# Attention weights turned in 32x32 blocks by VectorE and through device memory, instead of by TensorE

## What was changed

- The inverse row sum is applied by ScalarE to the exponentials themselves (`inverse`), so the diagonal, its matmul and the multiply of the result go.
- VectorE transposes 32x32 blocks of the 128x1024 tile (`turn`), SyncE writes the result to a scratch of 512 KB in device memory and reads it back with four transfers, one for each group of 32 partitions (`spread`), so that the blocks lie where whole transposes would have put them. `values` reads them with a stride.
- `values` of a head stands with `logits` two heads later. The last one stands behind unit `mo` 3.
- `cprev` writes to the two banks that the transposes used, and no longer waits for the small bank. The tokens' own input is loaded again into its first place and earlier in the list, and the four new tokens' keys are copied aside for that (`k_s`). Two small mLSTM steps change their PSUM banks.

```diff
@@ -183,20 +183,23 @@
     for g in range(HF):
         at = 6 + 3 * g
         put(slots[at], ("logits", g))
-        between = [("values", g - 1)] if g else []
         if slots[at + 1] == ("mv", 1, 0):
-            put(slots[at + 1], ("cprev", 0), ("turn", g), *between)
-        else:
-            put(slots[at + 1], *between, ("turn", g))
+            put(slots[at], ("cprev", 0))
+        if g > 1:
+            put(slots[at], ("values", g - 2))
+        put(slots[at + 1], ("inverse", g))
         if g + 2 < HF:
             put(slots[at + 1], ("kpart", g + 2))
+        put(slots[at + 2], ("turn", g))
+        if g + 2 < HF:
             put(slots[at + 2], ("klow", g + 2))
-    put(slots[6 + 3 * HF], ("values", HF - 1))
-    put(slots[-1], ("own", 0))
+        put(slots[at + 2], ("spread", g))
+    put(slots[6 + 3 * HF], ("values", HF - 2))
+    put(("mo", 3), ("values", HF - 1), ("late", 0))
+    put(slots[4 + 3 * HF], ("own", 0))
     put(("mo", 0), ("cprev", 1))
     put(("mo", 1), ("mturn", 0))
     put(("mo", 2), ("mscores", 0))
-    put(("mo", 3), ("late", 0))
     put(("ga", 0), ("mweights", 0))
     put(("ga", 2), ("mvalues", 0))
     put_at(("ga", 3), 4, ("mvalues", 1))
...
@@ -330,9 +331,10 @@
         lf_all = at("lf_all", mxz_at, [HF, 1])
         mx = take("mx", [P, 2])
         nb = take("nb", [P, 2])
-        ry = take("ry", [P, P])
         yt = take("yt", [P, P])
-        r_diag = take("r_diag", [P, P])
+        k_s = take("k_s", [P, WC, DS])
+        kT_s = take("kT_s", [P, HM, DS])
+        lgT = take("lgT", [P, SEQ])
         p_sum = take("p_sum", [P, 2])
         p_inv = take("p_inv", [P, 2])
         unread = take("unread", [P, 2])
...
@@ -683,10 +684,24 @@
                     else:
                         sp.dma_start(kB[at_1].bitcast(F32), kB[at_0].bitcast(F32)).then_inc(kB_in, 16)
                         sp.dma_start(kB_own[at_1, i // 2, 0:P].bitcast(F32), kB_own[at_0, i // 2, 0:P].bitcast(F32)).then_inc(kB_in, 16)
+                elif kind == "turn":
+
+                    sp.wait_ge(blocks_turned, i + 1)
+                    if i:
+                        sp.wait_ge(pT_in, 64 * i)
+                    sp.dma_start(o["blocks"], lgT[:]).then_inc(blocks_out, 16)
+                elif kind == "spread":
+
+                    sp.wait_ge(blocks_out, 16 * (i + 1))
+                    if i:
+                        sp.wait_ge(val_mm, i)
+                    for k in range(4):
+                        sp.dma_start(pT[k * QUAD:(k + 1) * QUAD].rearrange("l (q c) -> l q c", q=4),
+                                     o["blocks"].rearrange("(q l) (k c) -> k l q c", q=4, k=4)[k]).then_inc(pT_in, 16)
                 elif kind == "own":
-                    sp.wait_ge(nb_done, HF)
-                    sp.wait_ge(val_mm, HF)
-                    sp.dma_start(xg2[:], a["x_own"]).then_inc(own2_in, 16)
+                    sp.wait_ge(lg_mm, HF)
+                    sp.wait_ge(k_s_done, 1)
+                    sp.dma_start(xg[:], a["x_own"]).then_inc(own2_in, 16)
                 elif kind == "later":
 
                     unit_wait(sp, "mks", 1)
@@ -892,14 +908,13 @@
                 elif kind == "logits":
                     act.wait_ge(nb_done, i + 1)
                     nc.scalar.activation(lg[:], lg[:], ACT.Exp, bias=nb[:, i % 2:i % 2 + 1], accum_out=p_sum[:, i % 2:i % 2 + 1]).then_inc(exp_done, 1)
-                elif kind == "turn":
-                    act.wait_ge(turn_mm, i + 1)
-                    if i:
-                        act.wait_ge(val_mm, i)
-                    nc.scalar.copy(pT[:], TP[:]).then_inc(pt_done, 1)
+                elif kind == "inverse":
+                    act.wait_ge(p_inv_done, i + 1)
+                    nc.scalar.activation(lg[:], lg[:], ACT.Identity, scale=p_inv[:, i % 2:i % 2 + 1]).then_inc(p_done, 1)
                 elif kind == "mturn":
                     act.wait_ge(mturn_mm, 1)
-                    nc.scalar.copy(kTm[:].rearrange("p h d -> p (h d)"), SB[:]).then_inc(mturn_done, 1)
+                    act.wait_ge(blocks_turned, HF)
+                    nc.scalar.copy(kTm[:].rearrange("p h d -> p (h d)"), L1[:]).then_inc(mturn_done, 1)
                 elif kind == "slogits" and i == 1:
                     act.wait_ge(sl_max, 1)
                     nc.scalar.activation(px[:], TP[:, 0:PAST + DS], ACT.Exp, bias=s_max[:, 1:2], accum_out=s_max[:, 2:3]).then_inc(sl_exp, 1)
...
@@ -1216,6 +1231,8 @@
                     at_0, c, q = slice(i % 2 * DH, (i % 2 + 1) * DH), i // 2, i % 2
                     dve.wait_ge(kh_done, i + 1)
                     dve.wait_ge(kT_out, 16)
+                    if i == 0:
+                        nc.vector.tensor_copy(k_s[:], kT[:, :, SEQ:]).then_inc(k_s_done, 1)
                     if q == 0:
                         nc.vector.tensor_tensor(kL[at_0, c, 0:SEQ], kT[at_0, c, 0:SEQ], kA[at_0].bitcast(F32), ALU.subtract).then_inc(kl_done, 1)
                     else:
@@ -1226,28 +1243,29 @@
                     dve.wait_ge(lg_mm, i + 1)
                     dve.wait_ge(nF_masked, i + 1)
                     if i:
-                        dve.wait_ge(turn_mm, i)
+                        dve.wait_ge(blocks_turned, i)
                     nc.vector.memset(unread[:, 0:1], 0.0)
                     own.step(nc.vector.tensor_tensor_reduce(out=lg[:], in0=LP[:], in1=nF[:], scale=1.0, scalar=-3.0e38, op0=ALU.add, op1=ALU.max,
                                                             accum_out=mx[:, i % 2:i % 2 + 1]))
                     nc.vector.tensor_scalar(nb[:, i % 2:i % 2 + 1], mx[:, i % 2:i % 2 + 1], -1.0, None, ALU.mult).then_inc(nb_done, 1)
+                elif kind == "inverse":
+                    dve.wait_ge(exp_done, i + 1)
+                    nc.vector.reciprocal(p_inv[:, i % 2:i % 2 + 1], p_sum[:, i % 2:i % 2 + 1]).then_inc(p_inv_done, 1)
                 elif kind == "turn":
-                    dve.wait_ge(exp_done, i + 1)
+
+                    dve.wait_ge(p_done, i + 1)
                     if i:
-                        dve.wait_ge(val_mm, i)
-                    own.step(nc.vector.reciprocal(p_inv[:, i % 2:i % 2 + 1], p_sum[:, i % 2:i % 2 + 1]))
-                    nc.vector.tensor_scalar(r_diag[:], ident[:], p_inv[:, i % 2:i % 2 + 1], None, ALU.mult).then_inc(p_inv_done, 1)
+                        dve.wait_ge(blocks_out, 16 * i)
+                    nc.vector.transpose(lgT[:].rearrange("p (k j c) -> p j k c", k=4, j=NB), lg[:].rearrange("p (j k c) -> p j k c", j=NB, k=4)).then_inc(blocks_turned, 1)
                 elif kind == "values":
                     dve.wait_ge(val_mm, i + 1)
                     y_rows, odd = (slice(j * DH, (j + 1) * DH) for j in (i % 2, 1 - i % 2))
-                    nc.vector.tensor_copy(ry[y_rows], SB[y_rows, P:2 * P])
                     own.step(nc.vector.tensor_copy(yt[y_rows], SB[odd, 0:P]))
-                    own.step(nc.vector.tensor_tensor(yt[y_rows], yt[y_rows], SB[y_rows, 0:P], ALU.add))
-                    nc.vector.tensor_tensor(yf[y_rows, i // 2, 0:P], yt[y_rows], ry[y_rows], ALU.mult).then_inc(y_done, 1)
+                    nc.vector.tensor_tensor(yf[y_rows, i // 2, 0:P], yt[y_rows], SB[y_rows, 0:P], ALU.add).then_inc(y_done, 1)
                 elif kind == "cprev":
                     dve.wait_ge(cprev_mm, i + 1)
                     for j in range(2):
-                        ins = nc.vector.tensor_copy(Cx[:, 2 * i + j], SB[:, j * 256:j * 256 + DM + 1])
+                        ins = nc.vector.tensor_copy(Cx[:, 2 * i + j], (T0, T1)[i][:, j * 256:j * 256 + DM + 1])
                     ins.then_inc(cprev_done, 1)
                 elif kind == "mturn":
                     dve.wait_ge(mturn_mm, 1)
...
@@ -1513,51 +1531,36 @@
                         nc.tensor.matmul(L0[:], both, kB[:, 0:512], start=False, stop=True)
                         nc.tensor.matmul(L1[:, 0:PW - 512], both, kB[:, 512:], start=False, stop=False)
                         nc.tensor.matmul(L1[:, PW - 512:], both, kB_own[:, c, 0:P], start=False, stop=True).then_inc(lg_mm, 1)
-                elif kind == "turn":
-                    pe.wait_ge(exp_done, i + 1)
-                    if i:
-                        pe.wait_ge(pt_done, i)
-                    for j in range(NB):
-                        ins = nc.tensor.transpose(TP[:, j * P:(j + 1) * P], lg[:, j * P:(j + 1) * P], ident[:])
-                    ins.then_inc(turn_mm, 1)
                 elif kind == "values":
-                    pe.wait_ge(pt_done, i + 1)
-
-                    pe.wait_ge(p_inv_done, i + 1)
+                    pe.wait_ge(pT_in, 64 * (i + 1))
                     out_wait(pe, "fv", 1, NB - 1)
                     pe.wait_ge(cols_done, 3)
                     if i:
                         pe.wait_ge(y_done, i)
-                    if i >= VALUES_BEFORE[0]:
-                        pe.wait_ge(cprev_done, 1)
-                    nc.tensor.matmul(SB[:, P:2 * P], ones, r_diag[:], start=True, stop=True)
```

(38 more changed lines are left out.)

## The computation

```python
def fox_prompt(q, k, v, lf):                      # one block of 128 queries at a time
    logits = jnp.einsum('bthd,bshd->bhts', qb, k).astype(jnp.float32) * F_SCALE
    logits = logits + fb.transpose(0, 2, 1)[..., None] - f_keys[:, :, None, :]
    logits = jnp.where(kpos[None, :] <= qpos[:, None], logits, -jnp.inf)
    p = jax.nn.softmax(logits, axis=-1)
    return jnp.einsum('bhts,bshd->bthd', p.astype(v.dtype), v)

# mlstm_chunk, the state that earlier tokens leave (step "cprev"):
    c_new = decay[..., None, None] * c_st + jnp.einsum('bhs,bhsd,bhse->bhde', w_s, k, v)
```

## Baseline

| | before |
|---|---|
| median of 3 runs | 491.02 us (489.23 to 491.17) |
| profiled execution, its own time | 489.21 us |
| its span, slowest core (all cores) | 487.4 us (485.5 to 487.4) |
| TensorE matmul busy | 480.2 us (99%) |
| VectorE / ScalarE / GpSimd busy | 207.4 us (43%) / 123.9 us (25%) / 53.5 us (11%) |
| granted TensorE clock, of full speed | 0.996 to 1.000 |
| share of TensorE in the chain that ended last | 97% |
| from 150 to 260 us: VectorE busy in each 10 us | 3.1 to 6.6 us |
| from 150 to 260 us: DMA share in each 10 us | 0.00 to 0.51 |
| from 260 to 290 us: DMA share in each 10 us | 0.93 to 0.99 |

### One profiled run, no edit

One profiled execution on the slowest core, in us unless ns is written; L12 is line 12 of the kernel. 1 busy time (PEld: TensorE's weight loads), 2 busy tenths in 40 slices (PEclk: granted clock), 3 DMA queues, 4 the chain that ended last, 5 costly groups with the idle time before them and its releaser, 6 DMA issues.

```text
span 487.4 us, 9467 instructions; the slowest of 8 cores (485.5 to 487.4 us)
## 1 busy us (share of the span) xinstructions
PE 480.2 (99%) x3992; PEld 469.9 (96%) x3992; DVE 207.4 (43%) x501; ACT 123.9 (25%) x199; POOL 53.5 (11%) x94
## 2 busy tenths in 40 slices
PE   7999999999999999999999999999999999999996
PEld 7999999999999999999999989999999999999996
DVE  2964544665984656555333364153211111100005
ACT  5945454322114222222101013002301001010021
POOL 1000200220101202000005100002211111102110
PEclk9999999999999999999999999999999999999999
DMA  7991220141034423324216999668999898898931
GB/s 191 316 328 44 84 86 1 44 126 49 11 97 136 131 66 104 103 74 135 107 46 170 314 331 369 214 209 244 317 319 297 298 286 293 293 299 290 288 112 46
DMA packets 26921, 88.59 MB, mean 182 GB/s; under 512 B 3680, under 2 KB 5484, under 8 KB 26880
## 3 DMA queue, kind: packets, MB, share of 16 engines
q1 hardware_dynamic: 26160, 85.70, 55.2%
q0 software_dynamic: 576, 2.11, 1.5%
q10 hardware_dynamic: 144, 0.18, 0.3%
HBM read 84.23 MB, written 1.65 MB: 176 GB/s over the span
## 4 chain that ended last, share of the span: by engine, by line
PE 97%; DMA 1%; DVE 0%; ACT 0%; issue 0%; SPq 0%; DVEq 0%
PE unit_bank L1349 43%; PE unit_bank L1404 28%; PE unit_bank L1362 7%; PE unit_bank L1412 2%; PE logit_pair L1362 2%; PE small_bank L1536 2%; PE turn_pair L1521 1%; PE small_bank L1546 1%; DMA raw<-in_stream 1%; PE turn_pair L1362 1%; PE turn_pair L1349 1%; PE logit_pair L1349 1%; PE logit_pair L1507 0%; PE small_bank L1533 0%; PE logit_pair L1492 0%; PE logit_pair L1493 0%
## 5 line engine op out<-in xcount | busy, mean ns | idle before, releaser
L1404 PE MATMUL unit_bank<-wh,xh 128*128 128x256 f32 (+1 forms) x384 | 109.3, 285 | 0.0
L1404 PE MATMUL unit_bank<-wh,xl 128*128 128x256 f32 (+1 forms) x384 | 108.4, 282 | 0.0
L1404 PE MATMUL unit_bank<-wl,xh 128*128 128x256 f32 (+1 forms) x384 | 108.3, 282 | 0.0
L1349 PE MATMUL unit_bank<-x5g,raw 128*128 128x132 f32 x752 | 85.9, 276 | 0.0
L1349 PEld LDWEIGHTS unit_bank<-x5g,raw 128*128 128x128 f32 x752 | 85.2, 190 | 0.0
L1404 PEld LDWEIGHTS unit_bank<-wh,xh 128*128 128x128 f32 x384 | 72.3, 188 | 0.6 <-issue 0.3
L1404 PEld LDWEIGHTS unit_bank<-wl,xh 128*128 128x128 f32 x384 | 72.3, 188 | 0.2
L1404 PEld LDWEIGHTS unit_bank<-wh,xl 128*128 128x128 f32 x384 | 72.3, 188 | 0.0
L1349 PE MATMUL unit_bank<-xg,raw 128*128 128x132 f32 x304 | 38.7, 281 | 0.0
L1349 PEld LDWEIGHTS unit_bank<-xg,raw 128*128 128x128 f32 x304 | 35.7, 190 | 2.0 <-issue 1.8
L1349 PE MATMUL unit_bank<-hid,raw 128*128 128x132 f32 x320 | 36.5, 276 | 0.0
(11 more groups left out here) (351 smaller groups left out, 722.3 us busy)
## 6 DMA issues: line engine op xcount, KB each, us to landing
raw<-in_stream SPq DMA_DIRECT2D x115, 512.0 KB, 5.7
raw_last<-in_stream SPq DMA_DIRECT2D x10, 512.0 KB, 5.3
oraw<-in_stream SPq DMA_DIRECT2D x8, 512.0 KB, 11.6
nF<-scratch_fb SPq DMA_DIRECT2D x8, 512.0 KB, 3.7
xraw<-in_xT SPq DMA_DIRECT2D x7, 514.0 KB, 11.3
raw<-in_w_fg SPq DMA_DIRECT2D x2, 544.0 KB, 3.6
kA<-kA SPq DMA_DIRECT2D x4, 256.0 KB, 2.9
kB<-kB SPq DMA_DIRECT2D x4, 224.0 KB, 2.7
```

The lines of the kernel that those rows point to most:

```text
L1349: ins = nc.tensor.matmul(bank(n)[:, 0:TO], whole(p)[:, first:first + P], x[:, k], start=k == 0, stop=k == len(tiles) - 1)
L1404: ins = nc.tensor.matmul(bank(n)[:, 0:w], s, m[:, cols], start=k == 0 and j == 0, stop=k == KC - 1 and j == 2)
```

## Measured

Change in run time: +0.44%.

| | before | after |
|---|---|---|
| median of 20 runs | 489.46 us | 492.23 us |
| ratio of after to before, 95% interval | | 1.0044 (1.0023 to 1.0065) |
| spans of the cores in the profiled execution | 485.5 to 487.4 us | 481.6 to 495.4 us |
| TensorE matmul busy, slowest core | 480.2 us | 477.2 us (470.4 us on core 4) |
| TensorE's share of the chain that ended last | 97% | 81% |

The kernel became slower by 0.4%, where 480.2 us was forecast. Executions in which the cores of one die are held at a lower clock, or which took over 1.5% more than the fastest, are left out of every ratio but not out of the medians (without them after has 491.2 us), so the ratio is what counts. The profiled execution of after is one of its longer ones (497.24 us), so cores other than the slowest are read too: its fastest, core 4, took 481.6 us, four to six microseconds less than the cores of before.

The account below looks back on a forecast made before the run. TensorE was taken to bound the stretch where the heads are worked through; 8.2 us of transposes, 1.8 us of diagonal matmuls and 1.0 us of cprev's wait sum to 11.0 us saved, forecast 480.2 us, from 477.5 to 485.5.

Parts of the forecast that it names:

- 11 us off TensorE: Where the heads are worked through: transposes 8.2 us, matmul of ones by the diagonal 1.8 us, cprev's wait 1.0 us.
- 10 us of work leave TensorE: Eight heads: transposes at 1.02 us a head, 8.2 us, and matmul of ones by the diagonal, 0.22 us each, 1.8 us.
- the wait behind the state's matmuls (cprev): Wait for the small bank behind cprev, while VectorE's copies end, 194.01 to about 195.0 us: 1.0 us saved once.
- VectorE's transpose takes what a pass over the tile takes: Added VectorE work per head: a pass over 128x1024, 1.22 us, replacing three or four 0.3 us operations.
- a transfer of 512 KB takes about 3.7 us: Each head's round trip: the two transfers of 512 KB should take about 3.7 us each.
- SyncE's waits hold nothing back: SyncE's list: weight loads behind its waits are issued far enough ahead; no TensorE wait, or one or two microseconds in all.
- 17 us of room against 12 to 14 us: Each head's chain from maximum to read makes about 12 to 14 us; values come six projection units, over 17 us, after logits.
- the strongest way to lose: Gathering transfers or SyncE's waits delay tiles or weights: 2 us a head, 16 us, 496 us; slower by over 0.5%: 0.06.

## Looking back

### Why the gain did not come

**Main cause.** The forecast took 11 us off TensorE and expected one or two microseconds of new waits; the measured change was 0.4% slower. The transfers through the scratch (a write and a gathering for each head, its round trip) cost the gain, and by the way they meet in SyncE's one list of issues. With all eight heads' round trips the ratio to the kernel before is 1.0044; with those of heads 0 to 5 alone it is 0.990 (483.7 us), with those of heads 0, 6 and 7 alone 0.988 (483.5 us), and with head 0's alone 0.989 (483.7 us). So both sets together cost 7.3 to 8.2 us, and neither by itself costs anything. Read in the trace, the steps are these. SyncE may gather head 5's tiles only when head 4's values have been multiplied, and stands there until 223 to 225.7 us; the four weight loads of the next stage stand behind it in the list and go at 225 to 227.5 us, where they go at 219 to 221 us with the round trips of heads 1 to 5 left out. Head 6's write then queues behind their 2.1 MB and takes 6.7 to 9.1 us instead of 3.2 at most. The second load of the tokens' input comes 2 to 6 us later, VectorE waits for it with head 7's transpose behind it, and head 7's gathering falls onto the end of the last key unit. The 792 KB load of the decay rows, on which the next mLSTM steps hang, goes 2.2 to 3.6 us late on seven of eight cores and finds the gathering and 2.1 MB of cache pages ahead of it: 9.3 to 14.7 us from its issue to the work on it, where before had 5.0 to 6.3. TensorE waits up to 3.7 us there, 1.2 to 4.4 us for head 6's tiles, and on six cores 1.2 to 2.1 us for a weight piece issued behind the decay rows. At or behind such a wait the clock was at half (1.2 GHz) for 3.4 to 13.7 us on five of the eight cores.

**How the forecast put it, point by point.**

- *That 10 us of work leave TensorE.* Right. On core 4, the least disturbed, its busy time fell from 478.6 to 470.4 us, by 8.2 us, though after has about 3 us at half clock near 10 us there, which before has not.
- *That the wait behind the state's matmuls (cprev) gives 1.0 us more.* Wrong by 0.7 us: the wait of the chain was there, but TensorE did not idle through it. It was transposing head 3 in that time, and those transposes were already in the sum. The timeline of before, core 3 (start us, us, what, and in brackets the idle time ahead of it):

```profile
193.73 1.04 PE L1521 MATMUL turn_pair<-ident,lg 128*128 128x128 f32 x8
195.03 0.46 PE L1533 MATMUL small_bank<-r_diag,ones 128*128 128x128 f32 x2 [0.27 <-DVE Cx L1250]
```

- *That VectorE's transpose takes what a pass over the tile takes, 1.22 us.* Right: 1.24 us.
- *That a transfer of 512 KB takes about 3.7 us.* Too long where nothing is ahead of it (a write then took 2.6 to 3.1 us) and much too short elsewhere. Taken from a median of loads in a quiet stretch, it was used for a place where weights were in flight, and there the write took 6.7 to 9.1 us.
- *That SyncE's waits hold nothing back because weight loads are issued far ahead, so that TensorE gets one or two microseconds of new waits at most.* This is the step that failed: between 165 and 280 us TensorE waited 3.8 to 10.7 us on a core, where the kernel before waited 0.3 to 1.6 us. The late weight loads themselves held nothing up (with the round trips of heads 0 to 5 alone they go as late, and no core waits behind 202 us); the smaller transfers behind them did. The forecast followed each head's chain and each weight piece alone, 17 us of room against 12 to 14 us, and never asked what a late weight load would stand in front of.
- *That the strongest way to lose was 2 us of wait at each of eight heads, 496 us.* The time came near it, by another road: on cores 0 and 4 none of heads 1 to 5 was late at all, and the loss sits between 240 and 290 us.
- *What is missing even without the collision.* With six of eight round trips the gain was about 5.5 us, not 11. Of the missing part, 0.7 us is the double count, 1.4 us a new wait on every core (the low part of the keys stands behind VectorE's transpose in its order: 0.5 us at 171 us and 0.9 us at 199 us), and up to 1.3 us a wait for head 0's tiles. The first unit of the values also began 1 to 1.8 us later in all profiled executions of the changed kernels (median of the eight cores 74.7 to 75.5 us, in the one of before 73.7 us); near 10 us the clock was at half on all eight cores of after and on one of eight in before. Why was not tested, nor whether the start costs the rest.

**What stays open.** That head 5's gathering is the one that delays the weight loads is read in the trace; the run that took it away took those of heads 1 to 4 away too. Moves of single steps did not give the gain back: with the decay rows issued ahead of head 7's gathering, or the tokens' input loaded later, TensorE waited up to 4.7 and up to 7.3 us for another of these transfers (ratios 1.013 and 1.009). Bytes and waits share the cost: with a quarter of the bytes and every wait kept the ratio was 0.995, somewhat over half way from the change to the runs with fewer round trips. Another queue than SyncE's for the round trips was not tried. The Trainium skill ("DMA: Bandwidth & Descriptors", "Issuing engines are not separate DMA queues") says that issuing on several engines saves only time of the issuing sequencer; no run here shows whether that would do.

### To carry to other kernels

A transfer that has to wait is priced by what stands behind it in its issuer's list, and by what that will in turn be queued behind: draw the list of issues with their times for the stage, shift the held ones, and see which large load now goes in front of which small one. Take a transfer's duration from rows with the same traffic, not from a quiet stretch. When a wait is counted as a gain, look at what the engine did in that time: work that fills it must not be counted twice.

### What the runs showed of the hardware

- A write of 128 KB issued behind four loads of 512 KB let its successor go after 6.2 to 8.5 us, one of 512 KB after 6.7 to 9.1 us, and with nothing ahead one of 512 KB took 2.6 to 3.1 us and one of 128 KB 1.7 us: what was ahead weighed more than the size. The Trainium skill ("DMA: Bandwidth & Descriptors", "Queues, rings and completion order") states that each DMA engine takes the descriptors of a ring in their order, which agrees.
- A wait cost more than its own length. On the slowest core TensorE waited 3.7 us for the matmul by `dn`, and with the clock at half behind it the work from there to the decoding logits took 16.8 us instead of 10.5. The Trainium skill ("TensorE: Matmul & The Clock Gate", "What's actually happening") has the clock depend on TensorE's activity; the granted clock in these rows fell from 1.00 to 0.50 behind idle time, which agrees.
- A loss that needs two parts of a change together is seen by neither alone: with the round trips of heads 0 to 5, and with those of heads 0, 6 and 7, the kernel ran at 483.7 and 483.5 us.
